# Linear attention: gating of seven of eight output blocks moved into the last gate panels, norm of the sample outputs seven steps earlier

### What does this kernel compute?

```python
def gla_mixer(h, s0, w_q, w_k, w_v, w_gk1, w_gk2, b_gk, w_r, g_norm, w_o):
    ...
    o, s_new = gla_recurrence(q, k, v, lg, s0)
    o = rmsnorm(o, g_norm) * jax.nn.silu((h @ w_r).reshape(B, T, GLA_HEADS, GLA_DV))
    return o.reshape(B, T, GLA_HEADS * GLA_DV) @ w_o, s_new
```

### Which lines change?

SiLU, gating and the high and low parts of blocks 0 to 6 are put into steps 54 to 63 of the gate panels. Block 7 stays behind them, as its gate panel ends with step 63. The squares of the sample outputs go to step 49, their sum, root and norm from step 58 to step 51. Waits are added: gating n waits for the turned outputs of its head, the last two turns on TensorE wait until the sample sums are read, since they share a bank, and the sums wait only for the turns before step 51.

```diff
--- before.py
+++ after.py
@@ -385,7 +385,8 @@
         SQ_AT = {14 * h + 4: h for h in range(H_G)}
         SO_AT = {14 * h + 7: h for h in range(H_G)}
         SD_AT = {14 * h + 9 + 2 * g: (h, g) for h in range(H_G) for g in range(NSEQ // 2)}
-        LAST_TURN, SAMPLE_SUM = 56, 58
+        LAST_TURN, SAMPLE_SUM = 56, 51
+        SILU_AT, GATE_AT = {54: (0, 1, 2), 55: (3, 4, 5), 57: (6,)}, {55: (0, 1), 56: (2, 3), 57: (4, 5), 58: (6,)}
         GATE_STEPS = 11
 
         def turned_by(s):
@@ -921,9 +922,11 @@
                 act.wait_ge(os_ps, 2 * h + 2)
                 fn(os_[:, 2 * h:2 * h + 2, :], sk_bank_g[:, P + NS:P + 3 * NS].rearrange("p (e t) -> p e t", e=2), ACT.Copy).then_inc(os_done, 1)
 
-            def sample_rstd():
+            def sample_squares():
                 act.wait_ge(os_done, 2 * H_G)
                 fn(os2[:], os_[:], ACT.Square).then_inc(os_done, 1)
+
+            def sample_rstd():
                 act.wait_ge(os_ps, 2 * H_G + 1)
                 fn(osr[:], sk_bank_g[:, 0:P].rearrange("p (h t) -> p h t", h=H_G), ACT.Ln, scale=1.0 / DV, bias=col("eps")).then_inc(os_done, 1)
                 act.wait_ge(os_done, 2 * H_G + 2)
@@ -959,17 +962,19 @@
                     sample_products(SQ_AT[s])
                 if s in SO_AT:
                     sample_outputs(SO_AT[s])
+                    if SO_AT[s] == H_G - 1:
+                        sample_squares()
                 if s == LAST_TURN:
                     turned_outputs(NU - 1)
                 if s == SAMPLE_SUM:
                     sample_rstd()
-            gate_values(0)
-            for n in range(DC):
-                if n + 1 < DC:
-                    gate_values(n + 1)
-                gated_hi(n)
-                if n == 1:
-                    split_hi(P_G2 + 1)
+                for n in SILU_AT.get(s, ()):
+                    gate_values(n)
+                if s > 56:
+                    gated_hi(s - 57)
+            split_hi(P_G2 + 1)
+            gate_values(DC - 1)
+            gated_hi(DC - 1)
             log_exp_table()
 
             def output_squares(p0, t0, n, gain):
@@ -1470,6 +1475,9 @@
             def gate_outputs(n):
 
                 h, e = divmod(n, 2)
+                dve.wait_ge(og_done, 2 * (NU - H_G + h + 1))
+                if n == 0:
+                    dve.wait_ge(gated, 2)
                 dve.wait_ge(silu_done, n + 1)
                 v.tensor_tensor(by_unit(silr[:, n, :]), by_unit(silr[:, n, :]), units_of((g_k if e else g_q)[:, h, :])[:, :, 0:P], ALU.mult).then_inc(gated, 1)
                 v.tensor_tensor(silr[:, n, SEQ:NT], silr[:, n, SEQ:NT], os_[:, n, :], ALU.mult).then_inc(gated, 1)
@@ -1496,15 +1504,14 @@
                     sample_states(*SD_AT[s])
                 if s == SAMPLE_SUM:
                     sample_norm()
-            dve.wait_ge(og_done, 2 * NU)
-            dve.wait_ge(gated, 2)
-            gate_outputs(0)
-            for n in range(DC):
-                if n == DC - 2:
-                    leave(P_G2 - 1, silr[:, DC - 1, :], rstd_x)
-                if n + 1 < DC:
-                    gate_outputs(n + 1)
-                gated_lo(n)
+                for n in GATE_AT.get(s, ()):
+                    gate_outputs(n)
+                if s > 57:
+                    gated_lo(s - 58)
+            gated_lo(DC - 2)
+            leave(P_G2 - 1, silr[:, DC - 1, :], rstd_x)
+            gate_outputs(DC - 1)
+            gated_lo(DC - 1)
 
             def residual(event, n, t_last, y, gain, ch):
 
@@ -2215,6 +2222,8 @@
                 heads = sum(k < gla_slot(n + 1) + 1 for k in SO_AT)
                 if heads:
                     pe.wait_ge(os_done, 2 * heads)
+                if n >= NU - 2:
+                    pe.wait_ge(os_done, 2 * H_G + 2)
                 for e in range(2):
                     last = nc.tensor.transpose(turn_bank_g[:, e * P:(e + 1) * P], on[:, n % 2, e * P:(e + 1) * P], ident[:])
                 last.then_inc(ot_ps, 1)
@@ -2264,7 +2273,7 @@
 
             def sample_sums():
                 pe.wait_ge(os_done, 2 * H_G + 1)
-                pe.wait_ge(og_done, 2 * NU)
+                pe.wait_ge(og_done, 2 * turned_by(SAMPLE_SUM))
                 for e in range(2):
                     last = mm(sk_bank_g[:, 0:P], ones[:], os2[:, e::2, :], start=e == 0, stop=e == 1, skip_group_check=True)
                 last.then_inc(os_ps, 1)
```

### What did one profiled run look like?

One profiled execution on the slowest core, in us unless ns is written; L12 is line 12 of the kernel. 1 busy time (PEld: TensorE's weight loads), 2 busy tenths in 40 slices (PEclk: granted clock), 3 DMA queues, 4 the chain that ended last, 5 costly groups with the idle time before them and its releaser, 6 DMA issues.

```text
span 1525.8 us, 31329 instructions
## 1 busy us (share of the span) xinstructions
PE 1446.5 (95%) x11260; PEld 1320.1 (87%) x11260; DVE 921.5 (60%) x1496; ACT 675.2 (44%) x1263; POOL 564.2 (37%) x561
## 2 busy tenths in 40 slices
PE   6999999899999999998899999998979999999997
PEld 6999998799999999997886556665969999999996
DVE  4632436589888882225657744443579888885223
ACT  5333435355666662215412544443254566665211
POOL 2432113335445444341330044441425454544333
PEclk9999999999999999999999999999999999999999
DMA  4242222213232322223221089980212323222221
GB/s 160 71 138 97 111 70 97 88 56 108 87 110 82 110 76 77 95 84 113 75 91 45 1 264 285 284 260 29 84 47 97 111 82 110 82 76 94 95 89 70
DMA packets 55610, 160.20 MB, mean 105 GB/s; under 512 B 7553, under 2 KB 25474, under 8 KB 54226
## 3 DMA queue, kind: packets, MB, share of 16 engines
q1 hardware_dynamic: 49362, 137.82, 27.3%
q0 software_dynamic: 6144, 20.98, 4.6%
HBM read 150.72 MB, written 8.05 MB: 104 GB/s over the span
## 4 chain that ended last, share of the span: by engine, by line
PE 78%; DVE 12%; ACT 4%; issue 3%; POOL 1%; DMA 0%; SPq 0%; ACTq 0%; DVEq 0%; POOLq 0%
PE lin L2063 36%; PE lin L2349 22%; PE lin L2545 4%; PE px L2622 2%; PE px L2586 2%; PE px L2533 1%; PE px L2590 1%; DVE x L1523 1%; DVE tb L1517 1%; PE px L2262 1%; PE px L2553 1%; PE px L2128 1%; DVE xg_l L1341 1%; PE lin L2499 1%; DVE c L1586 1%
## 5 line engine op out<-in xcount | busy, mean ns | idle before, releaser
L674 POOL TENSOR_TENSOR w_l<-w_raw,w_h 128x1024 fp32r<-128x1024 f32 (+1 forms) x62 | 174.6, 2815 | 355.7 <-ACT w_h L791 234.2
L2063 PE MATMUL lin<-xg_h,w_h 128*128 128x272 f32 x960 | 224.1, 309 | 34.1 <-DVE xg_l L1341 26.0
L2063 PE MATMUL lin<-xg_l,w_h 128*128 128x272 f32 x960 | 208.5, 292 | 0.0
L2063 PE MATMUL lin<-xg_h,w_l 128*128 128x272 f32 x960 | 208.1, 292 | 0.0
L2063 PEld LDWEIGHTS lin<-xg_h,w_h 128*128 128x128 f32 x960 | 158.1, 193 | 46.9 <-DVE xg_l L1341 20.2
L2349 PE MATMUL lin<-xq_h,wq_r 128*128 128x272 f32 x864 | 179.9, 296 | 5.5 <-ACT part L1040 5.4
L669 POOL TENSOR_TENSOR w_l<-w_raw,w_h 128x1024 fp32r<-128x1024 f32 (+2 forms) x39 | 98.0, 2513 | 214.0 <-ACT w_h L791 214.0
L791 ACT ACTIVATE w_h<-w_raw 128x1024 fp32r<-128x1024 f32 (+2 forms) x77 | 83.6, 1087 | 210.2 <-PE lin L2063 191.6
L2349 PE MATMUL lin<-xq_h,w_h 128*128 128x272 f32 x576 | 166.2, 289 | 0.3
L2349 PE MATMUL lin<-xq_h,w_l 128*128 128x272 f32 x576 | 166.0, 288 | 0.0
L2349 PE MATMUL lin<-xq_l,w_h 128*128 128x272 f32 x576 | 165.4, 287 | 0.0
(11 more groups left out here) (360 smaller groups left out, 3111.4 us busy)
## 6 DMA issues: line engine op xcount, KB each, us to landing
wq_raw<-w SPq DMA_DIRECT2D x36, 1024.0 KB, 4.9
w_raw<-w SPq DMA_DIRECT2D x67, 512.0 KB, 3.5
w_raw<-w SPq DMA_DIRECT2D x30, 704.0 KB, 4.1
pages<-cache SPq DMA_DIRECT2D x128, 160.0 KB, 3.8
pages<-cache POOLq DMA_DIRECT2D x128, 160.0 KB, 3.8
St<-state SPq DMA_DIRECT2D x4, 1024.0 KB, 5.2
gla_s<-St SPq DMA_DIRECT2D x4, 1024.0 KB, 3.9
w_raw<-w SPq DMA_DIRECT2D x4, 576.0 KB, 4.1
```

The costliest lines, as they stand in the source:

```text
L674: g.tensor_tensor(w_l[:, p % 2, 0:n], w_raw[:, p % 2, 0:n], w_h[:, p % 2, 0:n].bitcast(F32), ALU.subtract).then_inc(w_lo, 1)
L2063: last = mm(lin[:, 2 * out_set + half, 0:HALF], w[:, slot, (w0 + k) * P:(w0 + k + 1) * P], (v[ch] if isinstance(v, list) else v[:, ch, :]) ...
```

### How fast was the old version?

| | |
|---|---|
| median of 3 runs | 1530.73 us (1529.43 to 1531.11) |
| profiled execution | 1527.54 us, span 1525.8 us |
| TensorE busy | 1446.5 us, 95% |
| VectorE busy | 921.5 us, 60% |
| ScalarE busy | 675.2 us, 44% |
| GpSimd busy | 564.2 us, 37% |
| chain that ended last | PE 78%, DVE 12%, ACT 4%, issue 3% |
| granted TensorE clock, mean | 0.981 |

### What was expected?

VectorE, the narrow engine, was to finish the low parts at 244.6 us, a gain of 5.2 us; GpSimd's stalls of 1.6 and 2.2 us made it 248.4 us, a gain of 1.4 us. Forecast 1529.0 us, range 1525.5 to 1531.8.

### Did it help?

Run time stayed within half a per cent, down by 0.27%.

| | before | after |
|---|---|---|
| median | 1529.62 us (1528.54 to 1531.11, 9 runs) | 1525.28 us (1524.35 to 1526.89, 9 runs) |
| ratio | | 0.9973, 95% interval 0.9964 to 0.9982 |
| span of the profiled execution | 1525.8 us | 1523.0 us |
| granted TensorE clock, mean | 0.981 | 0.985 |

The change makes the kernel 0.27% faster (4.1 us, interval 2.8 to 5.5 us). The forecast was reckoned from the median of the first three runs, 1530.73 us; nine runs give 1529.62 us.

A forecast was written before the change was run, and what follows sets the result against it.

The forecast's parts named there:

- The release that the gain was reckoned from: Behind the gate panels, the last of eight blocks' low parts was to release TensorE at 249.85 us before the change.
- the ceiling: Nine chunk steps of 0.75 us fit in TensorE's 12.75 us wait, 6.75 us, so at most 6.0 us to win.
- the first collision with a weight split: GpSimd's split of the first output panel (233.8 to 236.2 us) meets VectorE's fifth gating, costing about 1.6 us.
- the eighth block's chain: Block seven's eviction, SiLU, gating, high and low part, behind the seven low parts, was to add 3.5 us.
- the second collision: GpSimd's next weight split (240.1 to 242.5 us) meets VectorE's low parts, costing 2.2 us.
- The sum for VectorE's work up to the first low part: Seven gatings at 0.71 us, two state updates of 0.8 and one eviction of 0.65, given as 7.05 us.
- The start of VectorE's gating: VectorE is free from about 229.6 us, the old start of the state update plus 0.44 us for earlier sums.
- The half clock: TensorE waits about 1.9 us at 237.1 us and again later; half clock may return and take most of the gain.

### Why was the prediction wrong?

The forecast was next to no change (1529.0 us, range from 1525.5); measured were 1525.28 us and a ratio of 0.9973. The forecast meant a gain of 1.7 us against the 1530.73 us of three runs, and the gain was 4.1 us, more than twice that. Part of the miss in the time itself is the baseline, 1.1 us lower with nine runs: 0.9973 of 1530.73 us would be 1526.6 us.

**Main cause of the measured outcome.** SiLU, gating, high and low parts of seven blocks stood behind the gate panels, where VectorE fed TensorE one block in 1.34 us, and TensorE needs 0.75 us for a chunk step at full clock. From the last gate matmul pair to the eviction of the second output panel the kernel before took 19.95 us, the changed one 16.65 us, 3.30 us less. The parts, in this order and from one profiled execution each: the norm of the sample outputs moved alone won 0.71 us, SiLU moved as well 0.08 us, and gating with the high and low parts inside the gate panels 2.51 us. Three executions of the changed program gave 16.65, 16.70 and 16.66 us. The interval of the timed gain, 2.8 to 5.5 us, holds the 3.30 us; with the norm alone and with SiLU as well the timed ratios were 0.9993 and 0.9994, which are not told from 1.

**The release that the gain was reckoned from, and with it the ceiling: wrong, and this step failed.** The prediction took the low part that released TensorE at 249.85 us for the last of eight, and left seven chunk steps behind it; so nine steps, 6.75 us, lay in the 12.75 us before it and at most 6.0 us were to be won. It was the seventh block's. Only seven chunk steps had been done, nine were left: the first output panel, which needs the eighth block and nothing of the second panel, was evicted at 252.43 us, not at about 251. All sixteen steps, eight for each of the two output panels, are 12.0 us; they took 19.5 us (237.1 to 256.6), so 7.5 us were to be won. Every gain that was reckoned from 249.85 us was too small by the same mistake, 0.76 us, as the eighth low part ended at 250.61 us. After the change it ended at 246.51 us, 247.84 us when the 1.33 us that the profiled execution was ahead are added: 2.8 us sooner, where the prediction had 1.4 us. The other 0.6 us is, to 0.1 us, what is left of three errors that in part cancelled, which is luck: the first collision with a weight split was put 0.7 us too low and the eighth block's chain 0.8 us (3.5 instead of 4.3), but the 2.2 us that the second collision was to take from VectorE's low parts were not lost. TensorE won another 0.5 us, as it came to the eighth block 0.85 us after its low part before the change and 0.33 us after it behind the change; that makes the 3.30 us.

The sum for VectorE's work up to the first low part also has a slip: its terms, seven gatings at 0.71, two state updates of 0.8 and an eviction of 0.65, add up to 7.22 us, not 7.05.

**The start of VectorE's gating: right.** Predicted at 229.6 + 0.8 = 230.4 us; measured at 229.05 us in an execution that was 1.33 us ahead, 230.38 us.

**The first collision with a weight split: right in kind, too small.** Predicted 1.6 us on the fifth gating. The six SiLU ran at a pitch of 0.57 us, not 0.64, so the split came 0.2 us sooner and caught a 32-column multiply of the fourth: 2.44 us instead of 0.18. It is the cause of the first of TensorE's two waits: with GpSimd's split of the first output panel cut to an eighth, and the rest left out, the multiply took 0.49 us, TensorE's wait fell from 2.45 to 0.50 us, and the stretch from 16.65 to 14.70 us.

**The second collision: right that it comes, wrong in who waits.** VectorE was to lose 2.2 us of low parts. Instead its seven low parts ran through in 4.52 us, 0.65 us each, and GpSimd waited: its split took 4.96 us and ended 2.23 us behind the low parts. So it was not the eighth block's low part that TensorE waited for, but this split, for 1.18 us. The eighth block came just in time: its low part ended at 246.51 us, and TensorE, released at 244.47 us, reached its step three steps later, at 246.84 us. The Trainium skill, "SBUF — State Buffer", section "Who interferes with whom", says that a VectorE instruction with two SBUF inputs and a GpSimd instruction that reads SBUF lock a shared port pair against each other, that the later one is held, and that the order of issue decides. The trace agrees both ways. In the first collision GpSimd's split started at 232.31 us and VectorE's multiply at 232.40 us, and VectorE ended 0.06 us behind GpSimd. In the second VectorE's low parts had started at 237.66 us and the split at 239.45 us, and GpSimd was held, over several VectorE instructions that followed without a gap. In the kernel before, low parts and gatings alternated with gaps in which VectorE waited for ScalarE, and the split came first (2.37 us; the gating beside it took 2.42 us).

**The half clock: it came back in some executions, but cost the changed kernel nothing in this stretch.** The prediction had that it may come back and take most of the gain. Four executions show the same wait of 2.45 us, three of the changed kernel and one with the split of the second output panel cut to an eighth; behind it the clock fell to 0.50 in two and stayed at 1.00 in two. In one of the two at half clock, an execution of the changed kernel, the stretch was still 16.70 us, because the later wait for the second split took it up: 0.08 us instead of 1.18. In the kernel before it cost nothing either: 1.36 us for a chunk step at half clock is about the 1.34 us in which VectorE delivered a block, and TensorE still waited 0.29 us for the seventh. Where the second split had been cut to an eighth, no wait of that length was left to hide it: its matmuls took 1.4 us longer, and TensorE came to the eighth block 1.0 us after its low part was ready.

**What stays open.** With the first split cut, the stretch was 1.95 us shorter, yet the whole kernel's ratio of 0.9973 (0.9961 to 0.9984) is that of the changed kernel, and the two intervals, 1.8 and 1.4 us each way, can't tell the kernels apart. In the profiled execution 1.5 us of the 1.95 were given back between 377 and 382 us: the changed kernel had run at half clock ahead of a wait for ScalarE there and waited 0.34 us, the other ran at full clock, waited 1.87 us and was at half clock behind the wait. Whether its other executions do the same is not shown. With the second split cut, to 0.9981 (0.9971 to 0.9991), no further gain was shown; the stretch was 16.73 us with half clock in it and is put at 15.7 us without, an estimate from the rows of that execution. Executions of one and the same program differ by as much: two of the changed kernel, with the stretch within 0.04 us, had spans of 1526.0 and 1522.8 us.

### What carries over to other kernels?

Before a ceiling is reckoned from the chain of waits, count the matmuls on both sides of the release and check them against the eviction that follows; here one block too far made 7.5 us into 6.0. Moving elementwise work into a phase that TensorE fills pays by the whole list that moves, not by its head: the norm and SiLU alone gave 0.8 us, gating with them 3.3. When VectorE runs two-input operations on SBUF without a gap, a GpSimd split of weights that is due at the same time ends only behind them, so look for the engine that will be held, and for what waits on it.

### What did the hardware show unexpectedly?

GpSimd did not get in between VectorE instructions that follow each other without a gap. A split of 1024 columns took 4.96 us, one of 128 columns 3.05 us, and where the low parts ended 0.7 us earlier against its start, 1024 columns took 4.31 us; they ended 2.23, 0.31 and 2.24 us behind the seventh of VectorE's low parts, about what such a split takes undisturbed (2.37 us for 1024 columns in the kernel before; 0.30 us for an eighth of that, an estimate by proportion).

The half clock is not a fixed price of a wait. Four executions have a TensorE wait of 2.45 us behind the last gate panel and no other wait just ahead of it; two went on at full clock and two at half for 2.9 to 3.2 us. In the kernel before, the wait of 2.65 us was followed by half clock for about 6.0 us. With norm and SiLU moved, a wait of 2.47 us was followed by half clock for 5.8 us, and with the norm alone a longer one, 3.41 us, by only 2.8 us.
